# Attention in steps of two heads: score matmuls of both row halves in alternation, a probability buffer per head

## The diff under test

A step list that went head by head, tile by tile, now goes tile by tile with the two heads of a pair one behind the other. The scores of both are issued together at every second step, their matmuls in alternation, and wait for both score buffers. The transposed probabilities have a buffer per head; the values of the two heads follow at two neighbouring steps, then pause for two. VectorE makes both row maxima at the step of the first head.

```diff
         for m in range(4):
-            for half in range(2):
-                for qt in range(4):
-                    todo.append((m, half, qt, NT))
-                if both:
-                    for qt in range(4, 6):
-                        todo.append((m, half, qt, 2))
+            for qt in range(6 if both else 4):
+                for half in range(2):
+                    todo.append((m, half, qt, NT if qt < 4 else 2))
...
                 sc[n].after = [qk]
+                if n % 2:
+                    join(sc[n - 1], sc[n])
...
             mm = add("pvmm", nk=todo[n][3])
-            mm.pt = n // 2 % 2
-            mm.after = [soft[n + 1], vt]
+            mm.pt = n % 2
+            mm.after = [soft[n + 2], vt]
...
-            s_scores(n + 2)
-            if n % 2 == 0 and n >= 4:
+            values = n >= 4 and n % 4 < 2
+            if n % 2 == 0:
+                s_scores(n + 2)
+                s_scores(n + 3)
+            if values:
                 s_pv(n - 4).in_turn = True
-            tr[n] = add("trans", na=False, eb=n % 2, col=n % 2 * P, nk=todo[n][3], has_turn=True, qt=todo[n][2])
-            tr[n].pt = n // 2 % 2
-            tr[n].in_turn = n % 2 == 0 and n >= 4
+            tr[n] = add("trans", na=False, eb=n % 2, col=n // 2 % 2 * P, nk=todo[n][3], has_turn=True, qt=todo[n][2])
+            tr[n].pt = n % 2
+            tr[n].in_turn = values
             tr[n].after = [soft[n - 2]]
             s_soft(n)
-            if n % 2 == 0 and n >= 4:
+            if values:
                 s_pv_out(n - 4, tr[n])
...
+                elif s.kind == "scores" and not s.na:
+
+                    if s.joined:
+                        continue
+                    duo = (s, s.partner)
+                    wait_steps(s.after)
+                    for x in duo:
+                        free_scores(x.st, x)
+                    parts = segs(TT) if s.nk == NT else [(TX, TC)]
+                    for n in range(3):
+                        for lo, sz in parts:
+                            for x in duo:
+                                r = slice(64 * x.half, 64 * x.half + 64)
+                                q = (SQl if n == 2 else SQh)[r, x.pair, x.qt * P:x.qt * P + P]
+                                k = (SKl if n == 1 else SKh)[r, lo:lo + sz]
+                                at = lo if s.nk == NT else 0
+                                ins = pe.matmul(SP_[:, x.st, at:at + sz], q, k, start=n == 0, stop=n == 2)
+                                if n == 2 and lo == parts[-1][0]:
+                                    ins.then_inc(score_mm[x.st], 1)
...
-                            give(dve.tensor_reduce(st[:, 2:3], SP_[:, x.st, 0:nk], AX.X, ALU.max, negate=True))
+                        elif not x.joined:
+                            for v in (x, x.partner):
+                                scores_in(v.st, v)
+                                give(dve.tensor_reduce(ST[:, v.eb, 2:3], SP_[:, v.st, 0:nk], AX.X, ALU.max, negate=True))
```

More of the change, by code:

```diff
@@ L407, in plan @@
             s_scores(m)
+        for m in range(2):
             s_soft(m - 2)
@@ L412, in plan @@
         for n in range(len(todo)):
-            s_scores(n + 2)
-            if n % 2 == 0 and n >= 4:
+            values = n >= 4 and n % 4 < 2
[3 more added lines that the diff above has]
+            if values:
                 s_pv(n - 4).in_turn = True
-            tr[n] = add("trans", na=False, eb=n % 2, col=n % 2 * P, nk=todo[n][3], has_turn=True, qt=todo[n][2])
-            tr[n].pt = n // 2 % 2
-            tr[n].in_turn = n % 2 == 0 and n >= 4
+            tr[n] = add("trans", na=False, eb=n % 2, col=n // 2 % 2 * P, nk=todo[n][3], has_turn=True, qt=todo[n][2])
+            tr[n].pt = n % 2
+            tr[n].in_turn = values
             tr[n].after = [soft[n - 2]]
             s_soft(n)
-            if n % 2 == 0 and n >= 4:
+            if values:
                 s_pv_out(n - 4, tr[n])
-        for n in (len(todo) - 4, len(todo) - 2):
+        for n in (len(todo) - 4, len(todo) - 3):
             mm = s_pv(n)
@@ L708, in _ @@
                     ex = EX[x.eb][:, 0:x.nk * P]
-                    pool.tensor_scalar(ex, ex, ST[:, x.qt % 2, 6:7], None, ALU.mult).then_inc(ex_scaled, 1)
+                    pool.tensor_scalar(ex, ex, ST[:, x.eb, 6:7], None, ALU.mult).then_inc(ex_scaled, 1)
         @block.tensor
@@ L866, in _ @@
                     q = slice(s.qt * P, s.qt * P + P)
[L867 to L870, removed]
+                    qh, ql, kh, kl = (x[r, s.pair % 2] for x in (Qh, Ql, Kh, Kl))
                     for n, (x, y) in enumerate(((qh, kh), (qh, kl), (ql, kh))):
[L872 to L881, removed]
+                        _, at_l, at_c = score_at(s.qt)
+                        k0, nl = min(c for c in NA_CHUNKS[s.qt]) * P, (s.nk - 2) * P
+                        pe.matmul(SP_[:, 0, at_l:at_l + nl], x[:, q], y[:, k0:k0 + nl], start=n == 0, stop=n == 2)
+                        ins = pe.matmul(SP_[:, 0, at_c:at_c + TC], x[:, q], y[:, TX:TT], start=n == 0, stop=n == 2)
                     ins.then_inc(score_mm[s.st], 1)
@@ L1089, in _ @@
                     if x is not None:
-                        st, ex, nk = ST[:, x.qt % 2, :], EX[x.eb], x.nk * P
+                        st, ex, nk = ST[:, x.eb, :], EX[x.eb], x.nk * P
                         scores_in(x.st, x)
@@ L1399, in _ @@
                     if x is not None:
-                        st, ex, nk = ST[:, x.qt % 2, :], EX[x.eb], x.nk * P
-                        scores_in(x.st, x)
+                        st, ex, nk = ST[:, x.eb, :], EX[x.eb], x.nk * P
                         if s.na:
+                            scores_in(x.st, x)
                             dve.wait_ge(bias_in[x.n0 % 3], 16 * (x.n0 // 3 + 1))
@@ L1409, in _ @@
                                                           st[:, 2:3]))
-                        else:
-                            give(dve.tensor_reduce(st[:, 2:3], SP_[:, x.st, 0:nk], AX.X, ALU.max, negate=True))
+                        elif not x.joined:
+                            for v in (x, x.partner):
+                                scores_in(v.st, v)
+                                give(dve.tensor_reduce(ST[:, v.eb, 2:3], SP_[:, v.st, 0:nk], AX.X, ALU.max, negate=True))
                     y = s.trans
```

## What the kernel has to compute

```python
def attend(q, k, v):
    s = jnp.einsum('bqkgd,btkd->bkgqt', q, k).astype(jnp.float32) * (HEAD_DIM ** -0.5)
    p = jax.nn.softmax(s, axis=-1).astype(v.dtype)
    return jnp.einsum('bkgqt,btkd->bqkgd', p, v)

k_all = jnp.concatenate([kc, kx], axis=1)
v_all = jnp.concatenate([vc, vx], axis=1)
mix_x = jnp.concatenate([latent_attention(qx, k_all, v_all), fourier_mix(fx),
                         chunk_spatial_gate(ux, gvx, v_g, w_s, b_s)], axis=-1) @ w_out
if update_ctx:   # first layer only
    mix_c = jnp.concatenate([context_attention(qc, kc, vc), ...
```

## Baseline

| what | before |
|---|---|
| time, median of 3 runs | 3006.55 us (3005.95 to 3016.93) |
| the profiled execution's own time, and its span | 3007.32 us, 3005.5 us |
| TensorE matmul busy | 2804.0 us (93%) |
| VectorE, ScalarE, GpSimd busy | 1704.1, 938.5, 156.1 us |
| mean granted TensorE clock | 0.963 of full speed |
| row maximum, 768 columns, VectorE (L1411) | 958 ns median |
| exponential, 768 columns, ScalarE (L1097) | 898 ns median |
| scaling, 768 columns, GpSimd (L709) | 2206 ns median |

### Profiler output for the unedited kernel

The page is one execution under the profiler, slowest core; times in us unless marked ns, Lnnn a source line. Parts: engine busy times, 40 slices in busy tenths (PEclk is TensorE's granted clock), DMA queues, the critical chain, the costliest instruction groups (busy, mean ns, idle before and its releaser), DMA issues. The chain is left out here.

```text
span 3005.5 us, 36673 instructions
## 1 busy us (share of the span) xinstructions
PE 2804.0 (93%) x14298; PEld 2326.8 (77%) x14298; DVE 1704.1 (57%) x2637; ACT 938.5 (31%) x1440; POOL 156.1 (5%) x84
## 2 busy tenths in 40 slices
PE   7898999999999986998988999999999899999999
PEld 7777777877877875776866778888888677878887
DVE  3886666666577878785545455442333546554333
ACT  2212334444232221332334332122122335342222
POOL 0000000000000000000025200000000006200000
PEclk8999999999999998999998999999999999999999
DMA  5242343433245643432300024321222120122332
GB/s 205 91 141 92 99 140 119 137 125 126 93 157 185 194 128 118 135 109 78 123 4 1 25 82 141 119 92 63 64 63 64 48 85 1 38 82 91 98 92 97
DMA packets 88541, 296.33 MB, mean 99 GB/s; under 512 B 10289, under 2 KB 13361, under 8 KB 87857
## 3 DMA queue, kind: packets, MB, share of 16 engines
q1 hardware_dynamic: 88368, 293.98, 30.3%
HBM read 291.85 MB, written 2.10 MB: 98 GB/s over the span
## 5 line engine op out<-in xcount | busy, mean ns | idle before, releaser
L754 PE MATMUL turns<-h_hi,w_hi 128*128 128x512 f32 (+1 forms) x2480 | 800.7, 372 | 62.8 <-ACT u_padded L1124 31.9
L754 PE MATMUL turns<-h_hi,w_lo 128*128 128x512 f32 (+1 forms) x2480 | 780.3, 364 | 0.0
L754 PE MATMUL turns<-h_lo,w_hi 128*128 128x512 f32 (+1 forms) x2480 | 777.9, 363 | 0.0
L754 PEld LDWEIGHTS turns<-h_hi,w_hi 128*128 128x128 f32 x2480 | 424.6, 192 | 163.8 <-issue 64.8
L754 PEld LDWEIGHTS turns<-h_lo,w_hi 128*128 128x128 f32 x2480 | 422.0, 192 | 73.3 <-issue 1.0
L754 PEld LDWEIGHTS turns<-h_hi,w_lo 128*128 128x128 f32 x2480 | 420.6, 191 | 75.1
L1199 DVE TENSOR_TENSOR w_lo<-w_raw,w_hi 128x1024 fp32r<-128x1024 f32 x300 | 366.9, 1223 | 140.8 <-ACT w_hi L995 138.4
L995 ACT ACTIVATE w_hi<-w_raw 128x1024 fp32r<-128x1024 f32 x300 | 315.7, 1053 | 377.5 <-PE turns L754 354.7
L709 POOL TENSOR_SCALAR tmp<-tmp,softmax_stats 128x768 f32<-128x768 f32 (+1 forms) x80 | 155.9, 1951 | 2428.8 <-DVE softmax_stats L1427 2428.4
L1202 DVE SCALAR_TENSOR_TENSOR x_lat<-turns,modulation,x_lat 128x512 f32<-128x512 f32 x112 | 84.1, 751 | 336.9 <-PE turns L754 336.9
L754 PE MATMUL turns<-m_hi,w_lo 128*128 128x512 f32 (+1 forms) x768 | 233.2, 358 | 0.0
(11 more groups left out here) (212 smaller groups left out, 3405.2 us busy)
## 6 DMA issues: line engine op xcount, KB each, us to landing
w_raw<-in_wpack SPq DMA_DIRECT2D x300, 512.0 KB, 3.5
ada_raw<-in_adapack SPq DMA_DIRECT2D x176, 512.0 KB, 4.0
bias<-in_bias SPq DMA_DIRECT2D x64, 320.0 KB, 3.0
ada_first_a<-in_adapack SPq DMA_DIRECT2D x12, 512.0 KB, 8.7
x_lat<-in_xT SPq DMA_DIRECT2D x1, 2048.0 KB, 8.5
x_ctx<-in_ctxT SPq DMA_DIRECT2D x2, 1024.0 KB, 8.6
ada_first_b<-in_adapack SPq DMA_DIRECT2D x4, 512.0 KB, 14.7
cond_rows<-in_crow SPq DMA_DIRECT2D x4, 512.0 KB, 10.3
```

The source lines that it names most:

```text
L754: ins = pe.matmul(dst[:, lo:lo + sz], w, x[:, lo:lo + sz], start=first and n == 0, stop=last and n == 2)
```

## On the chip

The kernel now needs 1.8% more time.

The changed kernel takes 3062.51 us (median of 4 runs, 3059.41 to 3066.53) against 3007.95 us of the kernel before, run beside it: a ratio of 1.0176, 95% interval 1.0154 to 1.0198. It is slower by about 53 us.

What follows compares the result with a forecast made beforehand. The prediction took TensorE as nearly full before, then held up by waits for softmax statistics. It added 43 us for wide steps, some 6 for narrow ones and 12 for clock, giving 3067 us, range 3030 to 3110.

Steps and rivals of the forecast that it cites:

- The wait: Second layer's attention: scores of a pair wait for the softmax statistics just ahead, 2.1 us from transposes' end to scores.
- two rounds of copy and exponential: Wide steps without values: ScalarE does both rounds one behind the other before the next scores, about 4.1 us.
- The sum for four steps: Four 768-column steps: 9.4 us with values plus 6.1 without, 15.5 together against 12.80 before, so 2.7 more.
- The clock: Longer idle stretches of TensorE may cost granted clock: 12 us added, an estimate without a row.
- The narrow steps: The 16 narrow steps were claimed to add some 6 us in total.
- 49 us for the steps: Attention steps: 43 us for 64 wide ones at 0.68 us each, and some 6 us for 16 narrow ones.
- Overlap of the row halves: Scores on TensorE: two row halves running at once save about 1.0 us for each pair.
- The strongest way to the other side: TensorE the only limit, waits covered: 40 pairs save 1.0 us each, ending at 2967 us; faster by over 0.5%: 0.07.

## Looking back

### Why the prediction was right, and where a size was off

The forecast was 3067 us, slower, by a wait of TensorE ahead of each pair of scores; measured were 3062.51 us. The direction and the wait were right for the reason given. That the total came so near is in part luck, as shown below.

The main cause, as the runs showed it: the pair of scores stands first in TensorE's order and waits for both score buffers, so for the statistics of the softmax that follows TensorE's own last transposes. TensorE stood still there 36 times, 87.1 us in all, and its granted clock fell behind these waits (in the second layer's attention from 1.00 to 0.81). With nothing changed but the product with the values moved ahead of the scores at every second pair, 18 of the 36 waits of the scores were left (39.8 us), the values waited 20.2 us in their new place, and the kernel took 3004.95 us, 0.998 of the time before. With scores issued one step at a time, in the same order of steps, it took 3030.42 us.

- *The wait.* Expected was 2.1 us from the end of the transposes to the next scores, read from one case in the trace before. The changed kernel shows 2.15 us behind wide steps with values. Behind wide steps without values the forecast had two rounds of copy and exponential, about 4.1 us from the first transposes to the scores; with the clock held the trace shows 3.7 (2537.84 to 2541.56). In the changed kernel TensorE itself stood still for 2.45 to 3.08 us at these pairs in the second layer. Right.
- *The sum for four steps.* Expected were 9.4 us with values and 6.1 us without, 15.5 us at the full clock, against 12.8 before. With two or three matmuls that nobody reads put into each wait, which held the clock at 1.00 there, the measured parts are 9.26 and 5.85 us, 15.1 together. Right.
- *The clock: the mis-sized term.* The forecast added 12 us, an estimate without a row. The same run, with the unread matmuls in the waits, took 3021.18 us, some 40 us below the changed kernel. In the second layer alone, where the clock was 1.00 before and 0.81 after, holding it gave back 17.2 of 33.9 us. The trace of the kernel before held a hint: its first layer, where TensorE stood still eight times for 1.62 us, ran at 0.89, and its second layer, without such waits, at 1.00. The waits that were forecast are longer and come at every second step.
- *The narrow steps, a term that the runs do not bear out.* The forecast added 6 us for the 16 context steps. It did not count what the order before lost at these steps: in the first layer the transposes waited 15.9 us for GpSimd's scaling, and only 4.5 us in the new order. With values moved ahead of the scores, twelve steps of the first layer (eight wide, four narrow) took 37.49 us from scaling to scaling (1599.24 to 1636.73, clock 0.91) against 40.83 before (1561.47 to 1602.30, clock 0.87), while four wide steps of the second layer took 13.84 against 12.8: the new order is cheaper in the first layer with its narrow steps, not dearer. How much of this is the waits and how much the clock behind them was not parted.
- *Why the total came near all the same.* The forecast was 49 us for the steps and 12 for the clock. With the clock held, 15 us stayed (ratio 1.0051), and the other 40 or so went with the clock; a part of these 40 is the first layer, which then ran at 0.98 instead of the 0.89 of before. In the second layer alone, where that does not enter, the forecast's 0.68 us for each of 32 steps makes 22 us, and 16.7 stayed. Too much for the steps and too little for the clock made up for each other; that is luck.
- *Overlap of the row halves.* Expected was a saving of about 1.0 us for each pair. At the full clock a pair took 1.32 us from its first matmul's start to its last one's end, and one head alone 1.27 us, so the saving is about one head's time, as said. With the two heads one behind the other in the program a pair took 1.78 us and the kernel 3079.60 us. The gain is real, and it is smaller than the wait of 2.15 us and more that was bought with it.
- *The strongest way to the other side*, 2967 us if TensorE were the only limit, did not happen: TensorE's matmul records in the second layer's attention cover 109.0 of 147.0 us after, 108.0 of 112.0 before.

### What to carry to other kernels

When two units of work are fused to run at once on an engine, look at what both must wait for: the later of two conditions holds back the pair, and with it the work placed behind it on that engine, here TensorE's transposes and products with the values. Put work that can start sooner right ahead of that wait; here moving one block of matmuls ahead of every second wait brought the time from 3062.51 to 3004.95 us, against 3007.95 before the change. A wait on TensorE is to be priced twice, once as idle time and once as slower matmuls behind it, by the clock of the stretch.

### What the runs showed of the hardware

- Idle gaps of TensorE of 2.15 and 3.03 us, recurring every 6 to 12 us, were followed by matmuls at the lower level of the clock (0.74 granted from 2542.74 to 2562.24 us): six transposes behind a pair of scores took 1.49 us and a block of values 4.14 us, against 0.82 and 2.34 us with the clock held at 1.00. Unread matmuls of 1.10 and 1.53 us in the same gaps held the granted clock at 0.98 in the first layer and 1.00 in the second.
- A fall of the clock also came behind a gap of 1.62 us: in the kernel before, the granted clock was 1.00 from 1602.00 to 1612.90 us, a gap of 1.62 us ended at 1610.97, and from 1612.90 to 1616.00 the granted clock was 0.57.
- Matmuls of the two row halves overlap even when they do not alternate in the program: with one head's six matmuls ahead of the other's, the second head started 0.46 us after the first (2495.02 against 2494.56), and the pair took 1.78 us against 1.32 in alternation. The Trainium skill's page "TensorE: Matmul & The Clock Gate", section "Part 3: Packing small matmuls — row/col tiling", says that matmuls in different row groups of the array run at once; the trace agrees, with these 1.32 us for two heads, where one head alone took 1.27 us. The same section says that matmuls start strictly in program order; by the records of this run the second head's first pass (2495.02) started ahead of the 256 columns of the first head's second pass (2495.25), so here the measurement differs.
